# Issuing each load of a streaming kernel only when the load six places ahead has landed, and three places ahead for the last eight

## The chip, the cores and the metric

The kernel runs on 8 cores of one Trainium2 chip, as one launch. Each core computes 32 of the 256 positions of the output. The metric is the device time of the slowest core in microseconds, 400.07 us before the change (median of three runs).

## The reference

One decoder block over 16 meta tokens and 256 positions of width 2048: a mixer of pooling and causal convolution between an input and an output projection, then a product-key memory (PEER) of 16384 experts. For every position and each of 8 heads, 16 experts are chosen by a query; a row of `down` gives each expert's hidden value, a row of `up` is added with that weight.

```python
hn = rms_norm(h, mix_norm_g[l])
proj = hn @ w_in[l]
...
h = h + jnp.concatenate([ya, yb], axis=-1) @ w_out[l]
h = h + peer_ffn(rms_norm(h, ffn_norm_g[l]), peer_wq[l], peer_keys[l], peer_down[l], peer_up[l])
...
    q = (xn @ wq).reshape(B, T, PEER_HEADS, 2, PEER_HALF)
    ...
    top_score, pos = lax.top_k(cand_score, PEER_TOPK)
    gate = jax.nn.softmax(top_score, axis=-1).astype(xn.dtype)
    ...
        u = jnp.take(down, ib, axis=0)
        hidden = jnp.einsum("rd,rhkd->rhk", xb, u)
        act = gb * jax.nn.gelu(hidden, approximate=False)
        v = jnp.take(up, ib, axis=0)
        return jnp.einsum("rhk,rhkd->rd", act, v)
```

## The kernel before

Every core has 32 positions and needs all weights, so its work is a stream of loads of 128 rows of 8 KB (1.049 MB each) from HBM into a ring of 16 places in SBUF (`RING`, the tiles `ring0` to `ring15`). There are 124 of them.

Loads 0 to 59 are weight chunks of four matrices (`ORDER`: input projection, output projection, the convolution's pointwise product, queries). SP issues them in a loop at L308 to L311. Before load n it waits until load n-16 has been used (`wait_freed`, on `chunk_used`, which PE raises after the four products of a chunk, `products`, L577). Between them SP issues `pool_w` (L317), `keys` (L319) and, when the weights are out, the final gain `fg` (L322).

Loads 60 to 91 are the 32 *down* tiles: tile i holds, for 128 pairs of a position and a head, the chosen row of `down`. POOL issues them as indirect DMAs (L412), from the loop over `GATHERS`. Tiles 0 to 15 need the indices of the first four heads (`index_ready` 1), tiles 16 to 31 those of the rest. DVE multiplies each tile by the normalised positions and sums (`dot`, L1050), which frees the place (`hidden_ready`).

Loads 92 to 123 are the 32 *up* tiles, issued by POOL too (L408). Ahead of every four tiles POOL computes their indices in five small instructions (`aim`, L368 to L382), in which rows that a later tile holds again are skipped. PE adds each tile's rows into PSUM with its weights (`apply`, L819 and L822), nine of them between other products, the other 22 whole ones after the last `merge`, near 358 us. That frees the place (`up_used`). The last up tile is loaded in four quarters of 512 columns (L403), so that PE can start on each when it has landed (L850). Then follow the sum of squares, the final norm and the store.

Nothing but the order of the code on each queue and the places of the ring sets when a load goes out. A load has landed when its semaphore has risen by 16, one from each of the core's 16 DMA engines. `wait_loaded` is the wait for that, used by PE and DVE ahead of their work on a place:

```python
def wait_loaded(engine, load):
    if load < CHUNKS:
        engine.wait_ge(s_ring[load % RING], 16 * (load // RING + 1))
    else:
        engine.wait_ge(s_rows[load % RING], 16 * ((load - CHUNKS) // RING + 1))
```

Of the kernel before, what the change touches and what calls it, by code (L numbers as in the profile page):

```python
# [48 lines left out]
OUT0, PW0, OUT2, WQ0 = AT["out", 0, 0], AT["pw", 0, 0], AT["out", 0, 2], AT["wq", 0, 0]  # L49
WQ1 = AT["wq", 2, 0]  # L50
RING = 16
LAST_ROW = {"in": 3, "out": 3, "pw": 1, "wq": 3}


BLOCKS = 2
BLOCK_HEADS = HEADS // BLOCKS
TILES = BLOCKS * TOPK
PIECES = 4
PIECE = COLS // PIECES
HEAD = (PIECES - 1) * PIECE  # L60
SHARE = 384
EARLY_TILES = 2
BATCH = 4
HALF = TILES // 2
EXPERTS = NKEYS * NKEYS
SLOTS = TILES * P
SPLIT = 2 * COLS
# [55 lines left out]
def bass_hymba_peer_block(nc, hT_d, weights_d, pool_w_d, down_d, up_d, keys_d, vec_d, grow_d, fg_d, out_d):  # L123
# [13 lines left out]

    ring = [place(f"ring{slot}", [P, CHUNK])[0] for slot in range(RING)]
    xrep, o_xrep = place("xrep", [P, D])
# [94 lines left out]

    s_ring = [sem(f"ring_loaded{s}") for s in range(RING)]
    s_rows = [sem(f"rows_gathered{s}") for s in range(RING)]
    s_quarter = [[sem(f"quarter_gathered{q}_{b}") for b in range(4)] for q in range(QUARTERED)]
# [47 lines left out]
# [6 lines that stand above are left out]
    def wait_freed(engine, load):  # L291

        if load < CHUNKS:
            engine.wait_ge(chunk_used, load + 1)
        else:
            is_up, tile = GATHERS[load - CHUNKS]
            engine.wait_ge(up_used if is_up else hidden_ready, tile + 1)
# [6 lines left out]
    @block.sync  # L304
    def _(sp):
        sp.dma_start(hT[:], hT_d).then_inc(s_hT, 16)
        sp.dma_start(vec[:], vec_d).then_inc(s_vec, 16)
        for load in range(CHUNKS):  # L308
            if load >= RING:
                wait_freed(sp, load - RING)  # L310
            sp.dma_start(ring[load % RING][:, :], weights_d[load]).then_inc(s_ring[load % RING], 16)  # L311
            if load == 0:
                sp.dma_start(grow[:], grow_d).then_inc(s_grow, 16)
            if load == RING:

                sp.wait_ge(sq_sum_ready, 2)
                sp.dma_start(pool_w[:], pool_w_d).then_inc(s_pool_w, 16)  # L317
            if load == WQ1:
                sp.dma_start(keys[:], keys_d).then_inc(s_keys, 16)  # L319

        sp.wait_ge(xrep_step, 1)
        sp.dma_start(fg[:], fg_d).then_inc(s_fg, 16)  # L322
        sp.wait_ge(final, 1)
        sp.dma_start(out_d[:, 0:SHARE], out_sb[:, 0:SHARE]).then_inc(s_out, 16)
        sp.wait_ge(s_out, 16)
# [3 lines left out]
    def _(pool):  # L329
# [55 lines left out]
        for n, (is_up, i) in enumerate(GATHERS):  # L385
            load, quartered = CHUNKS + n, i - (TILES - QUARTERED)
            if not is_up and i % TOPK == 0:
                pool.wait_ge(index_ready, i // TOPK + 1)
            if is_up and i == 0:
                nc.gpsimd.tensor_copy(index_f[:], index[:]).then_inc(index_f_ready, 1)  # L390
            if is_up and i % BATCH == 0:
                aim(i // BATCH)
            if is_up and quartered >= 0:
                for b in range(4):
                    nc.gpsimd.tensor_scalar(index_4[:, quartered, b:b + 1], index_up[:, i:i + 1], 4.0, float(b),
                                            ALU.mult, ALU.add).then_inc(index_4_ready, 1)
            wait_freed(pool, load - RING)
            rows = ring[load % RING]
            if is_up and quartered >= 0:

                pool.wait_ge(index_4_ready, 4)
                for b in range(4):
                    nc.gpsimd.indirect_dma_start(  # L403
                        rows[:, b * COLS:(b + 1) * COLS], None, up_d.rearrange("n (b c) -> (n b) c", b=4),
                        bass.IndirectOffsetOnAxis(ap=index_4[:, quartered, b:b + 1], axis=0),
                        bounds_check=bound_4, oob_is_err=False).then_inc(s_quarter[quartered][b], 16)
            elif is_up:
                nc.gpsimd.indirect_dma_start(  # L408
                    rows[:, :], None, up_d, bass.IndirectOffsetOnAxis(ap=index_up[:, i:i + 1], axis=0),
                    bounds_check=bound, oob_is_err=False).then_inc(s_rows[load % RING], 16)  # L410
            else:
                nc.gpsimd.indirect_dma_start(  # L412
                    rows[:, :], None, down_d,
                    bass.IndirectOffsetOnAxis(ap=index[:, i:i + 1], axis=0)).then_inc(s_rows[load % RING], 16)
# [145 lines left out]
    def _(pe):  # L560
# [9 lines left out]
        def products(c, bank, stationary, k0):  # L570
# [4 lines left out]
            for k in range(4):  # L575
                part = k * width % P
                m = matmul(ps[part:part + width, bank, :], stationary[:, k0 + k, :],  # L577
                           ring[c % RING][:, k * COLS:(k + 1) * COLS], start=(r == 0 and k * width < P),
                           stop=(r == LAST_ROW[matrix] and (k + 1) * width + P > 4 * width))
            m.then_inc(chunk_used, 1)  # L580
# [606 lines left out]
```

## Time and profile before

| | us |
|---|---|
| median of 3 runs (399.55 to 400.16) | 400.07 |
| the profiled execution's own time | 399.79 |
| its span, core 3, the slowest | 398.2 |
| spans of the eight cores | 394.8 to 398.2 |

The profile holds one execution. A span runs from a core's first to its last instruction. The rows below are of core 3, with times in us from the start of its span. PE is the matrix engine, DVE the vector engine, ACT the scalar engine, POOL the engine that issues the gathers, SP the one that issues the weights. "DMA share" is the mean busy share of the core's 16 DMA engines. SPq is SP's queue while it is taken up by an issue.

### The profile page before, as it was taken

The numbers are of one execution on the slowest core, as the hardware profiler recorded it, in microseconds if no ns is written. First come the engines' busy times: TensorE is split into PE (matmuls) and PEld (weight loads), VectorE is DVE, ScalarE is ACT, GpSimd is POOL, SyncE is SP. The second block draws the span as 40 slices with busy tenths as digits, with TensorE's granted clock in tenths as the row PEclk, the third lists the DMA queues.
The fourth block names the chain that finished last, engine by engine and source line by source line (L and its number), as shares of the span: only waits on it lengthen the run. The fifth ranks groups of instructions, "written<-read, shape, count | busy, mean of one in ns | idle before, by whom it ended". The sixth has DMA issues, their size and how long they took to land.

```text
span 398.2 us, 5636 instructions; the slowest of 8 cores (394.8 to 398.2 us)
## 1 busy us (share of the span) xinstructions
PE 292.7 (74%) x1918; PEld 109.3 (27%) x1918; DVE 138.6 (35%) x230; ACT 116.4 (29%) x237; POOL 123.2 (31%) x140
## 2 busy tenths in 40 slices
PE   0897675888859675667545275888999988989864
PEld 0232222245323111024014031111222434355433
DVE  2400724600100021205221869999998110011001
ACT  2020201001500112010101015888988645440001
POOL 0000000024000000000585017889898644524700
PEclk9999998899675599556555655999999969987995
DMA  7999999999999999999999999999999999999981
GB/s 190 336 341 335 332 348 341 340 340 342 329 352 332 339 347 340 324 346 340 345 337 337 333 338 346 328 341 344 331 329 332 336 346 322 345 339 337 328 291 41
DMA packets 18927, 129.61 MB, mean 325 GB/s; under 512 B 2599, under 2 KB 2983, under 8 KB 3367
## 3 DMA queue, kind: packets, MB, share of 16 engines
q1 hardware_dynamic: 9364, 65.92, 49.0%
q0 software_dynamic: 9392, 63.26, 47.1%
q8 instruction: 17, 0.28, 0.3%
q10 hardware_dynamic: 144, 0.07, 0.1%
q14 instruction: 10, 0.08, 0.1%
HBM read 132.83 MB, written 0.26 MB: 334 GB/s over the span
## 4 chain that ended last, share of the span: by engine, by line
SPq 31%; DMA 23%; PE 22%; DVE 10%; issue 8%; ACT 3%; POOL 1%; DVEq 0%; ACTq 0%; POOLq 0%
SPq L311 29%; DMA ring<-in_weights 18%; DVE ring L1050 7%; PE ps L798 6%; PE ps L781 5%; DMA ring<-in_up,index_up 5%; ACT same L536 3%; PE ps L819 3%; PE ps L809 2%; PE ps L577 1%; PE ps L822 1%; PE ps L651 1%; PE ps L762 1%; POOL ring L408 1%; DVE onehot L1100 1%
## 5 line engine op out<-in xcount | busy, mean ns | idle before, releaser
L412 POOL DMA_INDIRECT ring<-in_down,index x32 | 50.9, 1592 | 126.2 <-PE ps L577 95.3
L536 ACT ACTIVATE same<-ps,small 128x1024 f32<-128x1024 f32 (+7 forms) x80 | 76.5, 962 | 39.3 <-PE ps L781 31.8
L1050 DVE SCALAR_TENSOR_TENSOR ring<-ring,xrep 128x2048 f32<-128x2048 f32 x32 | 71.4, 2288 | 14.0 <-DMA ring<-in_down,index 12.0
L577 PE MATMUL ps<-ring,hg 128*64 128x512 f32 x192 | 50.5, 650 | 28.1 <-DMA ring<-in_weights 27.9
L798 PE MATMUL ps<-same,spread 128*32 128x512 f32 (+3 forms) x288 | 50.3, 591 | 3.7 <-DVE spread L1059 3.7
L781 PE MATMUL ps<-onehot 96*128 96x512 bf16 (+3 forms) x144 | 44.8, 394 | 10.6 <-ACT same L536 9.2
L408 POOL DMA_INDIRECT ring<-in_up,index_up x31 | 38.0, 1226 | 23.7 <-PE ps L822 12.8
L577 PE MATMUL ps<-ring,xg 128*32 128x512 f32 x128 | 28.5, 965 | 22.2 <-DMA ring<-in_weights 22.2
L819 PE MATMUL ps<-ring,spread 128*32 128x384 f32 x248 | 36.2, 554 | 5.7 <-DMA ring<-in_up,index_up 4.2
L577 PE MATMUL ps<-ring,mix 128*32 128x512 f32 x128 | 24.6, 858 | 8.8 <-DMA ring<-in_weights 8.8
L577 PEld LDWEIGHTS ps<-ring,hg 128*64 128x64 f32 x192 | 14.3, 146 | 57.7 <-issue 57.5
L348 POOL TENSOR_TENSOR sum_a<-xp 128x126 f32<-128x126 f32 x4 | 1.6, 394 | 87.1 <-ACT xp L430 87.1
L781 PEld LDWEIGHTS ps<-onehot 96*128 96x128 bf16 x144 | 11.5, 101 | 52.5 <-issue 51.4
L822 PE MATMUL ps<-ring,spread 128*32 128x128 f32 x248 | 19.8, 300 | 0.7 <-issue 0.7
L426 ACT ACTIVATE y_in<-ps,small 128x512 f32<-128x512 f32 x6 | 4.1, 688 | 53.3 <-PE ps L577 53.3
L822 PEld LDWEIGHTS ps<-ring,spread 128*32 128x32 f32 x248 | 12.4, 123 | 15.2 <-issue 13.8
L798 PEld LDWEIGHTS ps<-same,spread 128*32 128x32 f32 x288 | 9.2, 110 | 26.0 <-issue 25.2
L577 PEld LDWEIGHTS ps<-ring,xg 128*32 128x32 f32 x128 | 4.3, 136 | 42.2 <-issue 42.1
L536 ACT ACTIVATION_READ_ACCUMULATOR same<-ps,small 128x1 f32 x80 | 15.7, 197 | 0.0
L1065 DVE COPY extra_sb<-ps 128x512 f32<-128x512 f32 x2 | 1.4, 692 | 38.7 <-PE ps L798 38.7
L877 DVE TENSOR_TENSOR glu<-ps,sig 128x256 f32<-128x256 f32 x2 | 0.8, 425 | 36.6 <-ACT sig L436 36.6
L463 ACT ACTIVATE y_q<-ps,small 128x512 f32<-128x512 f32 x4 | 2.8, 688 | 36.0 <-PE ps L577 28.7
(168 smaller groups left out, 276.5 us busy)
## 6 DMA issues: line engine op xcount, KB each, us to landing
ring<-in_weights SPq DMA_DIRECT2D x60, 1024.0 KB, 33.4
pool_w<-in_pool_w SPq DMA_DIRECT2D x1, 1024.0 KB, 33.2
keys<-in_keys SPq DMA_DIRECT2D x1, 1024.0 KB, 34.6
hT<-in_hT SPq DMA_DIRECT2D x1, 512.0 KB, 5.8
ring<-in_down,index POOLq DMA_INDIRECT x32, 32.3
ring<-in_up,index_up POOLq DMA_INDIRECT x31, 18.8
out<-out_sb SPq DMA_DIRECT2D x1, 192.0 KB, 2.1
vec<-in_vec SPq DMA_DIRECT2D x1, 160.0 KB, 6.2
```

The lines of the kernel that those rows point to most:

```text
L311: sp.dma_start(ring[load % RING][:, :], weights_d[load]).then_inc(s_ring[load % RING], 16)
L408: nc.gpsimd.indirect_dma_start(rows[:, :], None, up_d, bass.IndirectOffsetOnAxis(ap=index_up[:, i:i + 1], axis=0), bounds_check=bound, oob ...
L412: nc.gpsimd.indirect_dma_start(rows[:, :], None, down_d, bass.IndirectOffsetOnAxis(ap=index[:, i:i + 1], axis=0)).then_inc(s_rows[load % R ...
L426: nc.scalar.activation(y_in[:, n % 2, :], ps[:, B_IN[n % 2], :], ACT.Copy, scale=rstd1).then_inc(in_kept, 1)
L536: nc.scalar.activation(same[n % len(same)][:, lo - h * SPLIT:hi - h * SPLIT], seen.rearrange("p a c -> p (a c)")[:, lo - h * SPLIT:hi - h ...
L577: m = matmul(ps[part:part + width, bank, :], stationary[:, k0 + k, :], ring[c % RING][:, k * COLS:(k + 1) * COLS], start=(r == 0 and k * w ...
L781: m = matmul(ps[:, B_SAME[u % 2] + cb % 2, first - cb * COLS:COLS], onehot[0:DIGIT_ROWS, i * P:(i + 1) * P], onehot[0:DIGIT_ROWS, first:(c ...
L798: m = matmul(ps[part:part + OWN, B_EXTRA[cb // 4], first - cb * COLS:COLS], spread[:, i, :], same[n % len(same)][:, first - h * SPLIT:(cb ...
L809: m = matmul(ps[:, j // 4, j % 4 * OWN:(j % 4 + 1) * OWN], extra_sb[rows, half, j % 4 * P:(j % 4 + 1) * P], ident[rows, rows], start=True, ...
L819: matmul(ps[b * OWN:(b + 1) * OWN, B_UP[0], 0:HEAD], spread[:, i, :], rows[:, b, 0:PIECES - 1, :], start=False, stop=False)
L822: m = matmul(ps[b * OWN:(b + 1) * OWN, B_UP[1], 0:PIECE], spread[:, i, :], rows[:, b, PIECES - 1, :], start=False, stop=False)
L1050: v_.scalar_tensor_tensor(out=rows, in0=rows, scalar=1.0, in1=xrep[:], op0=ALU.mult, op1=ALU.mult, accum_out=hidden[:, i:i + 1]).then_inc( ...
```

## The change

Ahead of every weight chunk from the seventh on, SP also waits until the chunk six places ahead has landed in full. Ahead of every gather POOL does the same with the load six places ahead in the stream of 124 (for the first six gathers that is a weight chunk), and for up tiles 24 to 31 with the load three places ahead. The ring, the order of the issues and all else stay.

```diff
+AHEAD, AHEAD_LAST = 6, 3
...
+CLOSING = 8
...
         for load in range(CHUNKS):
             if load >= RING:
                 wait_freed(sp, load - RING)
+            if load >= AHEAD:
+                wait_loaded(sp, load - AHEAD)
             sp.dma_start(ring[load % RING][:, :], weights_d[load]).then_inc(s_ring[load % RING], 16)
...
             wait_freed(pool, load - RING)
+            wait_loaded(pool, load - (AHEAD_LAST if is_up and i >= TILES - CLOSING else AHEAD))
             rows = ring[load % RING]
```

SP's queue before, around the first use of a place for the second time (`ring_43` is place 0, `ring_44` place 1, and so on; in brackets the semaphores waited for):

```order
L311 DMA ring_58<-in_weights 128x2048
L311 DMA ring_43<-in_weights 128x2048 [waits chunk_used]
L317 DMA pool_w<-in_pool_w 128x2048 [waits sq_sum_ready]
L311 DMA ring_44<-in_weights 128x2048 [waits chunk_used]
L311 DMA ring_45<-in_weights 128x2048 [waits chunk_used]
```

The same stretch of SP's queue now:

```order
L315 DMA ring_58<-in_weights 128x2048 [waits ring_loaded9]
L315 DMA ring_43<-in_weights 128x2048 [waits chunk_used,ring_loaded10]
L321 DMA pool_w<-in_pool_w 128x2048 [waits sq_sum_ready]
L315 DMA ring_44<-in_weights 128x2048 [waits chunk_used,ring_loaded11]
L315 DMA ring_45<-in_weights 128x2048 [waits chunk_used,ring_loaded12]
```

Nothing has moved; each load has a landing to wait for as well, that of the place six before its own.

POOL's queue before, from the indices of the last four up tiles to its end:

```order
L368 TENSOR_TENSOR later_122<-later 128x8 [waits same_kept]
L371 TENSOR_TENSOR skip<-later_122 128x4 [waits index_up_step]
L374 TENSOR_SCALAR skip<-skip 128x4 [waits index_up_step]
L379 TENSOR_TENSOR skip<-skip,index_f 128x4 [waits index_up_step]
L382 CAST index_up<-skip 128x4 [waits index_up_step]
L408 DMA ring_51<-in_up,index_up 128x2048 [waits index_up_step,up_used]
L408 DMA ring_52<-in_up,index_up 128x2048 [waits up_used]
L408 DMA ring_53<-in_up,index_up 128x2048 [waits up_used]
L395 TENSOR_SCALAR index_110<-index_up 128x1 x4
L403 DMA ring_54<-in_up,index_110 128x512 [waits up_used,index_4_ready]
L403 DMA ring_54<-in_up,index_110 128x512 x3
```

The same now:

```order
L372 TENSOR_TENSOR later_122<-later 128x8 [waits same_kept]
L375 TENSOR_TENSOR skip<-later_122 128x4 [waits index_up_step]
L378 TENSOR_SCALAR skip<-skip 128x4 [waits index_up_step]
L383 TENSOR_TENSOR skip<-skip,index_f 128x4 [waits index_up_step]
L386 CAST index_up<-skip 128x4 [waits index_up_step]
L413 DMA ring_51<-in_up,index_up 128x2048 [waits index_up_step,up_used,rows_gathered5]
L413 DMA ring_52<-in_up,index_up 128x2048 [waits up_used,rows_gathered6]
L413 DMA ring_53<-in_up,index_up 128x2048 [waits up_used,rows_gathered7]
L399 TENSOR_SCALAR index_110<-index_up 128x1 x4
L408 DMA ring_54<-in_up,index_110 128x512 [waits up_used,rows_gathered8,index_4_ready]
L408 DMA ring_54<-in_up,index_110 128x512 x3
```

Here too only waits are added: gather place 8 (up tile 28, three before the last tile 31) ahead of tile 31, and of its four quarters the first alone waits.

## Rows read from the trace of the kernel before

**Rows 1.** The page: each engine's busy time.
```profile
PE 292.7 (74%) x1918; PEld 109.3 (27%) x1918; DVE 138.6 (35%) x230; ACT 116.4 (29%) x237; POOL 123.2 (31%) x140
```

**Rows 2.** Table of stretches: from:to, length, busy us of each engine, PEclk, DMA share, GB/s.
```profile
8.00:60.00 52.00, 39.31 (x162) 13.92 (x162) 15.92 (x19) 7.16 (x12) 0.00 (x0) 1.00 1.00 338
...
190.00:210.00 20.00, 11.21 (x48) 2.75 (x48) 5.71 (x8) 0.89 (x3) 14.10 (x13) 0.50 1.00 340
...
360.00:376.00 16.00, 14.95 (x224) 8.55 (x217) 0.00 (x0) 0.00 (x0) 10.14 (x18) 0.91 0.99 334
...
384.00:386.00 2.00, 0.32 (x12) 0.06 (x4) 0.00 (x0) 0.00 (x0) 0.00 (x0) 1.00 0.96 293
386.00:388.00 2.00, 1.36 (x16) 0.73 (x16) 0.00 (x0) 0.00 (x0) 0.00 (x0) 0.73 0.65 246
388.00:390.00 2.00, 1.04 (x16) 0.30 (x12) 0.00 (x0) 0.00 (x0) 0.00 (x0) 0.50 0.16 66
390.00:392.00 2.00, 2.00 (x36) 1.58 (x32) 0.00 (x0) 0.00 (x0) 0.00 (x0) 0.50 0.04 16
```

**Rows 3.** The waits of PE: who waited for whom, us in total, times, longest.
```profile
PE ps L577 <- DMA ring<-in_weights: 64.2, 41, 11.2
```

**Rows 4.** DMA issues: what, queue, operation, number, KB each, median us from issue to landing.
```profile
ring<-in_weights SPq DMA_DIRECT2D x60, 1024.0 KB, 33.4
...
hT<-in_hT SPq DMA_DIRECT2D x1, 512.0 KB, 5.8
ring<-in_down,index POOLq DMA_INDIRECT x32, 32.3
ring<-in_up,index_up POOLq DMA_INDIRECT x31, 18.8
out<-out_sb SPq DMA_DIRECT2D x1, 192.0 KB, 2.1
```

**Rows 5.** SP's issues of weights: duration in ns, least, median and most.
```profile
L311 SPq DMA_DIRECT2D ring<-in_weights x60: 345/2699/5362, 2.0 to 168.1; - x60
```

**Rows 6.** The chain that ended last: start, us, what; weights' end and kernel's end.
```profile
168.08 38.32 DMA ring<-in_weights
...
370.33 18.85 DMA ring<-in_up,index_up
389.32 1.50 PE ps L819 x8
390.82 0.43 PE ps L822 x8
391.25 1.31 PE ps L850 x24
```

**Rows 7.** The last tile's four quarters (L403): from issue to landing.
```profile
DMA to landing us min/median/max: 14.7/15.7/16.7
```

**Rows 8.** POOL in order of time: start, us, instruction, in brackets the idle time before.
```profile
192.66 1.18 POOL L412 DMA_INDIRECT ring<-in_down,index  x1 [95.06 <-PE ps L577]
...
291.54 1.94 POOL L408 DMA_INDIRECT ring<-in_up,index_up  x1 [0.27 <-issue]
...
302.84 2.30 POOL L408 DMA_INDIRECT ring<-in_up,index_up  x1 [0.85 <-POOL index_up L382]
...
351.29 1.10 POOL L408 DMA_INDIRECT ring<-in_up,index_up  x1 [0.84 <-POOL index_up L382]
360.74 0.99 POOL L408 DMA_INDIRECT ring<-in_up,index_up  x1 [8.35 <-PE ps L822]
...
370.33 0.99 POOL L408 DMA_INDIRECT ring<-in_up,index_up  x1 [0.27 <-issue]
...
377.01 0.99 POOL L403 DMA_INDIRECT ring<-in_up,index  x1 [0.27 <-issue]
```

**Rows 9.** PE in order of time at up tiles 28 and 29.
```profile
383.25 0.85 PE L819 MATMUL ps<-ring,spread 128*32 128x384 f32 x8 [0.96 <-DMA ring<-in_up,index_up]
...
386.64 1.28 PE L819 MATMUL ps<-ring,spread 128*32 128x384 f32 x8 [2.32 <-DMA ring<-in_up,index_up]
```

## The prediction

> **What bounds the kernel now.** I read the page's shares first. No compute engine fills the span: PE is busy for 74% of it, DVE, ACT and POOL for about a third each [rows 1]. Next the table of stretches, for its last two columns (busy share of the 16 DMA engines, and GB/s). In an early, a middle and a late stretch before 376 us the share is 0.99 or 1.00 and the rate 334 to 340 GB/s, whatever the compute engines do [rows 2]. So the transfers set the pace from end to end. A full load is 128 rows of 8 KB, 1.049 MB, and at 338 GB/s one lands every 1.049/0.338 = 3.10 us. Third, the waits and issues: PE stood 64.2 us at its weight products for weights [rows 3], and a weight chunk lands 33.4 us after its issue [rows 4]. That is 33.4/3.10 = 10.8 chunks in flight. SP is not waiting for a semaphore there: its issue instruction takes 2.7 us at the median, 0.35 at the least [rows 5], so the queue is full and holds SP back. A down gather lands after 32.3 us (10 in flight), an up gather after 18.8 us (6) [rows 4].
>
> Last the end. In the table the DMA share falls from 0.96 to 0.65, 0.16 and 0.04 in the four stretches of 2 us from 384 on [rows 2]: the 16 engines do not run out together. I read the first as dry at about 386 and the last at about 391.5, a **lead** of some 5.5 us of the fastest over the slowest. A tile counts as landed when the slowest engine has its part. The chain of waits says the same: the last whole up tile lands 18.85 us after 370.33, at 389.2, PE applies it from 389.32, and the quarters of the very last from 391.25 [rows 6]. The last quarter, issued at 377.01, lands at the least 14.7 us later, at 391.7 [rows 7, 8]. What follows takes 6.5 us to the end of the span at 398.2.
>
> **The change, part by part.** It removes nothing, adds 54 waits on SP and 64 on POOL (the four quarter issues share one), and moves no instruction past another on its queue. What it can change is when issues go out, and so how far the engines run apart.
>
> *Six ahead, weights.* Chunk n now goes out when n-6 has landed, with five others still under way: 5 x 3.10 = 15.5 us of work for the slowest engine, and 15.5 - 5.5 = 10 us for the fastest. Against that stands what an issue needs before its bytes flow. No row shows that alone; I bound it by the two ends of the trace. The store of 192 KB takes 2.1 us [rows 4], of which 0.192/0.338 = 0.6 are bytes: 1.5 us. The first load, 512 KB, takes 5.8 us, less 1.5 for its bytes: 4.3 us. Even 4.3 is under 10, so no engine runs dry. **Cost 0.** Queued behind the waiting SP stand pool_w, keys and the final gain; they keep their place in the order, and all go out with their neighbours. SP's 2.7 us per issue goes away and a wait for a landing takes its place; that is the same time under another name, since both follow the landings. PE's 64.2 us of waits for weights stay: the cover is the transfer itself.
>
> *Six ahead, gathers.* The last weight chunk lands at 206.4 (168.08 + 38.32 [rows 6]), which holds the sixth down gather to 206.4, where it now goes at 198.9 (192.66 [rows 8] and five steps of about 1.25 us). The five before it wait for earlier chunks, are in the queues by then, and cover 5 x 3.10 = 15.5 us from when the weights run out; the stretch 190 to 210 has share 1.00 at 340 GB/s now [rows 2] and keeps it. For up tiles POOL also computes indices between issues. The fourth up issue, now 291.54, moves to the landing of down tile 29, about 206.4 + 29 x 3.10 = 296; the five index instructions behind it move with it, and the fifth up issue goes from 302.84 to at most 307.3 [rows 8]. Up tiles 0 to 3 are under way then, due until some 315 at the slowest engine and 309.5 at the fastest. 307.3 plus 2.3 us of issue plus 1.5 is 311: here a leading engine might stand for 1 to 2 us, while the lagging engines have work. Cost 0 for the tile that counts, which is the slowest engine's; bound +0.5.
>
> *Three ahead, the last eight.* From the landings that PE shows (tile 28 at 383.2, 29 at 386.6 [rows 9]) I count back by 3.10: tile 21 lands at 361.4. So tile 24 goes out at 361.4, not 351.29; tile 25 at 364.5, not 360.74, where it had waited 8.35 us for PE to free its place; tile 30 at 380, not 370.33; the first quarter at 383.2 and the last 3 x 1.26 us later, at 387, not 377.01 [rows 8]. At each issue two tiles, 6.2 us, are left for the slowest engine; for the leading one 6.2 - 5.5 = 0.7. The issue itself takes 1.0, and bytes flow 1.5 to 4.3 us from its start. So the leading engines stand for 0.8 to 3.6 us at 361, and after that their lead is 2 to 4.7 us instead of 5.5.
>
> What is that worth? Divide rate by busy engines in the table. Before the end 338/16 = 21.1 GB/s for each; at 388 to 390 it is 66/(16 x 0.16) = 25.8, and at 390 to 392 about the same [rows 2]. A lagging engine is 1.22 times as fast while the others stand. It gets that time at 361 now, but loses it at the end, since the others finish later there. The lead that is taken out is paid at one place or the other: 0.22 x 0.8 to 3.6 us is won, 0.2 to 0.8 us, and some of it is given back. I take **-0.3 us**, about half of the middle of that, since the stretch 386 to 388 (share 0.65, 246 GB/s) shows that bandwidth is lost when more than three engines stand. The lower bound is perfect balance: after 386 there remain 2 x (246 + 66 + 16) = 656 KB, 1.9 us at 338 GB/s, so all would be there at 387.9 and not 391.4: -3.5 us. The upper bound is the last quarter: issued at 387, it lands 1.5 to 4.3 us later plus 0.8 for 262 KB, at 389.3 to 392.1, 0.4 later than now at worst; and if the closing loads also take 4.3 us to start, the chain issue to landing repeats at (1.0 + 4.3 + 65.5/25.8 = 2.5)/3 = 2.6 us per tile, under 3.10. A start of over 5.8 us would break it.
>
> The Trainium skill, page "DMA: Bandwidth & Descriptors", section "Rules for kernel authors", speaks against the change: issue a transfer early and wait for its semaphore late, so that its fixed cost is overlapped. Its section on one DMA through GpSimd puts that cost at about 2.0 us, mostly completion; by that as an estimate the leading engines would stand for about 1.3 us at 361, inside my bounds, and the sum would stay at -0.3.
>
> **Sum.** The profiled execution took 399.79 us (span 398.2 and 1.6 around it). 0 + 0 - 0.3 gives 399.5; the median of the three runs is 0.28 above the profiled one. I say **399.7**. A measurement of this kernel can tell about 0.2%, 0.8 us, from no change.
>
> **The rivals.** *Faster: the skew is really taken out.* If the engine that lags is slow through contention alone, every stop of the leading engines lets it catch up and total bandwidth holds: the end comes up to 3.5 us sooner, and PE, which follows the landings with 1.9 us per tile (1.50 + 0.43 [rows 6]) at a granted clock of 0.50 [rows 2], gives back a little. Half to all of it is -1.5 to -3.2: 398.6 to 396.9, at 397.9 in the middle. For it speaks the slow fading at the end; against it that more than three idle engines (16 - 338/25.8 = 3) lose bandwidth, at 361 as at the end.
>
> *Slower: the closing gate starves the engines.* The place is POOL from tile 24 on; the price is the time by which a round trip, landing seen, 1.0 us of issue, start and bytes, exceeds the three tiles of 9.3 us, or for the leading engines the 0.7 us left. It decides when a start under load takes over 5.8 us (then all engines stand, not the leading alone). At 6.7 us a tile takes (1.0 + 6.7 + 2.5)/3 = 3.4 us, 0.3 more than 3.10, for each of eight tiles: +2.4 us, 402.1 from 399.7. For it speaks that the one load issued into an empty queue took 4.3 us, without other traffic beside it; against it the 1.5 of the store.
>
> *Depth itself changes the rate.* No row shows six in flight for long. If all 370 us ran 0.5% off, it would be 2 us either way: 397.7 or 401.7. In the opening stretch the queue was still filling and the rate was 338, as later [rows 2], which speaks against it.
>
> **How the numbers follow.** No change 0.40, the skew taken out 0.31, the closing gate starving 0.17, depth faster 0.06, depth slower 0.06. So faster 0.37, same 0.40, slower 0.23. The no-change case has its own range 399.0 to 400.5. Over all, 396.6 (the far end of the faster rival, less a little) to 402.4 takes in the slower cases too and leaves only the far ends out.
>
> **What would show it.** Right: weights land about 18 us after issue where they took 33, down gathers about 18, closing up tiles about 9; DMA share still 0.99 or more from 8 to 360; a dip around 361 to 366; the fade at the end shorter and steeper; SP's issues at 0.4 us. Wrong: a share under 0.98 anywhere in 8 to 360; last landing more than 1 us off 391.7; PE's wait for weights off 64 us by more than 2.

## The result and the profile after

The changed kernel took 404.26 us at the median (403.21 to 405.49, six runs), the kernel before 399.9 us beside it (399.23 to 400.92). The ratio is 1.0104, with an interval of 1.0085 to 1.0123: **slower by 1.0%, 4.2 us** by the ratio (the two medians lie 4.4 apart). The forecast was 399.7 us and no change, the range 396.6 to 402.4. The profiled execution took 405.49 us, and its slowest core, core 4, has a span of 403.9 us.

The page of the kernel after: the slices of the span and the issues with their time to landing.

```profile
PE 296.2 (73%) x1918; PEld 109.3 (27%) x1918; DVE 139.1 (34%) x230; ACT 116.6 (29%) x237; POOL 117.2 (29%) x140
...
DMA  7999999999999999999999999999968999997994
GB/s 213 322 342 338 337 338 342 339 342 339 327 347 342 335 343 344 330 348 336 330 341 338 323 343 330 324 342 338 341 211 274 299 327 346 338 346 276 278 319 126
...
ring<-in_weights SPq DMA_DIRECT2D x60, 1024.0 KB, 19.0
...
ring<-in_down,index POOLq DMA_INDIRECT x32, 17.4
ring<-in_up,index_up POOLq DMA_INDIRECT x31, 13.1
```

The engines were busy for nearly the same time as before [rows 1]. The times to landing fell as the change says they should: 19.0, 17.4 and 13.1 us, from 33.4, 32.3 and 18.8 [rows 4]. What is new is two holes in the row GB/s. A slice is 403.9/40 = 10.1 us long; the 30th and 31st slice (293 to 313 us) hold 211 and 274 GB/s, the 37th and 38th (364 to 384) 276 and 278. Before there was only the fade at the end.

The table of stretches of core 4 after, columns as in [rows 2]:

```profile
8.00:60.00 52.00, 40.21 (x162) 13.91 (x162) 13.67 (x15) 5.88 (x10) 0.00 (x0) 1.00 1.00 334
190.00:210.00 20.00, 8.73 (x40) 1.15 (x40) 4.16 (x7) 0.95 (x3) 5.31 (x6) 0.51 0.99 337
280.00:300.00 20.00, 19.11 (x103) 4.62 (x104) 19.13 (x22) 17.40 (x35) 15.18 (x9) 1.00 0.91 314
300.00:320.00 20.00, 18.39 (x117) 6.51 (x117) 8.08 (x15) 13.18 (x29) 14.22 (x20) 0.92 0.80 250
...
360.00:380.00 20.00, 12.74 (x180) 5.67 (x176) 0.00 (x0) 0.00 (x0) 5.63 (x10) 0.79 0.86 284
...
394.00:396.00 2.00, 0.95 (x8) 0.46 (x12) 0.00 (x0) 0.00 (x0) 1.14 (x2) 0.50 0.95 270
396.00:398.00 2.00, 2.00 (x32) 1.27 (x28) 0.00 (x0) 0.00 (x0) 0.00 (x0) 0.50 0.53 179
398.00:400.00 2.00, 1.63 (x20) 0.85 (x15) 0.71 (x2) 0.87 (x4) 0.00 (x0) 0.81 0.04 8
```

Up to 280 the transfers run nearly as before (means over the eight cores: 339 GB/s against 340 from 60 to 190, 334 against 338 from 240 to 260). From 280 to 320 the share is 0.91 and 0.80, and from 360 to 380 it is 0.86; the same two stretches of core 3 before:

```profile
300.00:320.00 20.00, 18.40 (x115) 6.45 (x110) 9.23 (x17) 13.52 (x30) 14.29 (x20) 0.97 0.98 335
...
360.00:380.00 20.00, 17.82 (x248) 9.48 (x244) 0.00 (x0) 0.00 (x0) 11.88 (x19) 0.92 1.00 332
```

The fade is shorter after: share 0.95, 0.53, 0.04, where it was 0.96, 0.65, 0.16, 0.04 [rows 2].

So that no single core decides, I take the mean of the GB/s column over the eight cores. From 240 to 360 the rate after is below that of before by 4, 3, 15, 47, 4 and -8 GB/s in the six stretches of 20 us. That sums to 65 x 20 us = 1.3 MB, or 3.8 us at 338 GB/s. (The first two terms lie before the hole and make 0.4 us of it.) From 360 to 380 it is 294 against 334, another 0.8 MB or 2.4 us. At 380 the stream is thus 6.2 us late and at the end 4.2: the steeper fade gives back some 2.0 of the closing loads' 2.4. **By this balance, of one execution of each kernel, the first hole is 3.8 us and the closing loads about 0.4 net.** The experiments below test it.

**What makes the first hole** stands in POOL's order of time. First before, core 3, from the last down gather to the first up gather:

```profile
272.81 1.94 POOL L412 DMA_INDIRECT ring<-in_down,index  x1 [0.27 <-issue]
274.76 1.46 POOL L390 CAST index_f<-index 128x32 f32<-128x32 uint32 x1
276.20 0.19 POOL L368 TENSOR_TENSOR later<-later 128x8 f32<-128x8 f32 x1
...
284.20 2.29 POOL L408 DMA_INDIRECT ring<-in_up,index_up  x1 [0.85 <-POOL index_up L382]
```

And after, core 4:

```profile
282.64 0.99 POOL L417 DMA_INDIRECT ring<-in_down,index  x1 [1.22 <-DMA ring<-in_down,index]
285.94 2.58 POOL L417 DMA_INDIRECT ring<-in_down,index  x1 [2.32 <-ACT same L541]
288.53 1.47 POOL L394 CAST index_f<-index 128x32 f32<-128x32 uint32 x1
289.97 2.23 POOL L372 TENSOR_TENSOR later<-later 128x8 f32<-128x8 f32 x1
...
297.22 2.15 POOL L386 CAST index_up<-skip 128x4 uint32<-128x4 f32 x1
300.29 1.11 POOL L413 DMA_INDIRECT ring<-in_up,index_up  x1 [0.92 <-POOL index_up L386]
...
310.75 1.11 POOL L413 DMA_INDIRECT ring<-in_up,index_up  x1 [1.22 <-issue]
```

Down gather 31 went out at 272.81 and now at 285.94. Behind it on POOL stand a cast and the five index instructions of the first four up tiles, so nothing is issued for 11.4 us before and for 14.3 us now. (The profile puts the end of the wait at 285.94 down to ACT; the landing that released it is that of down 25, at 267.69 + 17.49 = 285.2 in the chain that ended last.) The landings of the 16 engines show whether their queues last that long. The table has core 4 in both kernels, with the times at which the first and the last of its engines had their part of a load:

| load | before | after |
|---|---|---|
| last down gather (down 31) issued | 269.67 | 285.94 |
| its parts landed, first and last engine | 295.0 and 304.4 | 297.6 and 303.3 |
| first up gather (up 0) issued | 283.20 | 300.29 |
| its parts landed, first and last engine | 297.7 and 306.9 | 304.1 and 306.1 |
| parts of up 4 landed | 307.8 and 315.2 | 315.5 and 320.5 |

When the pause began, the queues held 34.7 us of work for the slowest engine before, and 25.3 for the fastest. Now they hold six gathers, 17.4 us for the slowest and 11.7 for the fastest, which is less than the pause of 14.3. And the first part of up 0 lands 3.8 us after its issue. So 6.5 us lie between the first parts of down 31 and up 0, where a load takes 3.1: the leading engine stands for some 3 us, I estimate. For the slowest it is 2.8 us, so it does not stand. Its part of up 0 even lands 0.8 us sooner than before; but its part of up 4 lands 5.3 us later.

**The second hole**, POOL after, core 4, from tile 24 on:

```profile
367.40 1.10 POOL L413 DMA_INDIRECT ring<-in_up,index_up  x1 [8.63 <-DMA ring<-in_up,index_up]
...
387.65 0.99 POOL L413 DMA_INDIRECT ring<-in_up,index_up  x1 [3.75 <-DMA ring<-in_up,index_up]
...
394.45 1.00 POOL L408 DMA_INDIRECT ring<-in_up,index  x1 [0.30 <-issue]
```

Each closing gather waits for a landing. The chain that ended last, after, shows what three of them cost:

```profile
350.32 16.30 DMA ring<-in_up,index_up
...
367.40 7.03 DMA ring<-in_up,index_up
...
375.19 11.70 DMA ring<-in_up,index_up
...
387.65 7.27 DMA ring<-in_up,index_up
...
395.05 1.50 PE ps L824 x8
396.56 0.43 PE ps L827 x8
396.99 1.54 PE ps L855 x24
```

From a landing to the issue that it releases pass 0.8 us (350.32 + 16.30 = 366.62, then 367.40), and the three gathers of this chain that go into the thinned queues land after 7.0 to 11.7 us. The chain now goes through POOL three times in the last 40 us; before, one gather of 18.85 us covered that end [rows 6].

### The profile page after: what moved, and what is told of

It reads as the page before. It is cut to its first block, busy times and chain, and to the rows that moved or that the text cites. A ratio compares the mean times of both kernels' runs of the same rounds, so it can differ in the third digit from the quotient of the medians.

```text
span 403.9 us, 5754 instructions; the slowest of 8 cores (398.9 to 403.9 us)
## 1 busy us (share of the span) xinstructions
PE 296.2 (73%) x1918; PEld 109.3 (27%) x1918; DVE 139.1 (34%) x230; ACT 116.6 (29%) x237; POOL 117.2 (29%) x140
## 4 chain that ended last, share of the span: by engine, by line
DMA 83%; POOL 7%; issue 6%; SPq 1%; PE 1%; POOLq 0%; ACT 0%; DVE 0%; DVEq 0%; ACTq 0%
DMA ring<-in_weights 50%; DMA ring<-in_up,index_up 17%; DMA ring<-in_down,index 16%; POOL ring L413 2%; POOL ring L417 2%; SPq L315 1%; POOL later L372 1%; POOL index_up L386 1%; POOL skip L375 1%; POOL skip L383 1%; PE ps L855 0%; PE ps L824 0%; POOL index_f L394 0%; POOL skip L378 0%; PE ps L861 0%
## 5 line engine op out<-in xcount | busy, mean ns | idle before, releaser
L417 POOL DMA_INDIRECT ring<-in_down,index x32 | 52.8, 1649 | 137.5 <-issue 98.2
L1055 DVE SCALAR_TENSOR_TENSOR ring<-ring,xrep 128x2048 f32<-128x2048 f32 x32 | 71.6, 2284 | 17.4 <-DMA ring<-in_down,index 17.4
L824 PE MATMUL ps<-ring,spread 128*32 128x384 f32 x248 | 38.5, 630 | 13.9 <-DMA ring<-in_up,index_up 13.9
L413 POOL DMA_INDIRECT ring<-in_up,index_up x31 | 34.7, 1118 | 42.8 <-DMA ring<-in_up,index_up 28.3
L582 PE MATMUL ps<-ring,xg 128*32 128x512 f32 x128 | 27.2, 918 | 25.3 <-DMA ring<-in_weights 25.3
L582 PE MATMUL ps<-ring,mix 128*32 128x512 f32 x128 | 23.0, 808 | 10.6 <-DMA ring<-in_weights 10.6
L827 PE MATMUL ps<-ring,spread 128*32 128x128 f32 x248 | 18.7, 330 | 0.0
L827 PEld LDWEIGHTS ps<-ring,spread 128*32 128x32 f32 x248 | 11.9, 136 | 18.4 <-issue 17.6
L824 PEld LDWEIGHTS ps<-ring,spread 128*32 128x32 f32 x248 | 8.9, 127 | 20.2 <-issue 19.5
## 6 DMA issues: line engine op xcount, KB each, us to landing
ring<-in_down,index POOLq DMA_INDIRECT x32, 17.4
ring<-in_up,index_up POOLq DMA_INDIRECT x31, 13.1
```

Of the source, the lines that this page charges most:

```text
L413: nc.gpsimd.indirect_dma_start(rows[:, :], None, up_d, bass.IndirectOffsetOnAxis(ap=index_up[:, i:i + 1], axis=0), bounds_check=bound, oob ...
L417: nc.gpsimd.indirect_dma_start(rows[:, :], None, down_d, bass.IndirectOffsetOnAxis(ap=index[:, i:i + 1], axis=0)).then_inc(s_rows[load % R ...
L824: matmul(ps[b * OWN:(b + 1) * OWN, B_UP[0], 0:HEAD], spread[:, i, :], rows[:, b, 0:PIECES - 1, :], start=False, stop=False)
L827: m = matmul(ps[b * OWN:(b + 1) * OWN, B_UP[1], 0:PIECE], spread[:, i, :], rows[:, b, PIECES - 1, :], start=False, stop=False)
L1055: v_.scalar_tensor_tensor(out=rows, in0=rows, scalar=1.0, in1=xrep[:], op0=ALU.mult, op1=ALU.mult, accum_out=hidden[:, i:i + 1]).then_inc( ...
```

## The experiments

They ran on other chips, on which the kernel before took 405.9 to 406.6 us. So I compare ratios, each against the kernel before on the same chip, with 95% intervals; why these chips are slower I do not know. The columns: when the last down gather and the first up gather were issued, and the rates of the two stretches, all of them means over the eight cores of the profiled execution.

| kernel | ratio (interval) | last down | first up | GB/s 300-320 | GB/s 360-380 |
|---|---|---|---|---|---|
| before | 1 | 269.0 | 281.7 | 333 | 334 |
| the change | 1.0104 (1.0085 to 1.0123) | 284.3 | 296.2 | 286 | 294 |
| after_again | 1.0125 (1.0079 to 1.0171) | 289.2 | 300.0 | 284 | 301 |
| weights_only | 0.9997 (0.9971 to 1.0024) | 273.0 | 285.5 | 328 | 335 |
| six_everywhere | 1.0105 (1.0067 to 1.0143) | 288.0 | 300.2 | 289 | 334 |
| closing_only | 1.0034 (1.0007 to 1.0062) | 272.3 | 284.7 | 331 | 268 |
| indices_early | 1.0039 (1.0014 to 1.0065) | 292.5 | 295.7 | 306 | 292 |
| down_only | 1.0070 (1.0043 to 1.0098) | 289.1 | 299.0 | 297 | 334 |
| up_only | 1.0057 (1.0027 to 1.0087) | 272.5 | 291.5 | 313 | 282 |
| last_downs_free | 1.0061 (1.0030 to 1.0092) | 283.5 | 295.7 | 309 | 287 |
| evened_then_free | 1.0045 (1.0022 to 1.0068) | 271.7 | 284.2 | 329 | 274 |
| closing_four | 1.0009 (0.9982 to 1.0036) | 272.1 | 284.6 | 333 | 309 |
| up_six_only | 1.0042 (1.0017 to 1.0068) | 272.4 | 291.9 | 305 | 332 |
| down_nine | 1.0021 (0.9994 to 1.0048) | 278.8 | 292.3 | 317 | 334 |
| downs_0_to_25 | 1.0027 (1.0008 to 1.0047) | 284.1 | 296.6 | 305 | 333 |
| ups_from_8 | 0.9997 (0.9979 to 1.0015) | 273.3 | 285.7 | 330 | 331 |
| six_but_handover | 1.0042 (1.0020 to 1.0064) | 283.4 | 296.1 | 312 | 332 |

The row of before is from the first chip; on the slower ones the kernels that leave the handover from down to up alone issue their first up gather at 284 to 286, and that is their mark.

### Which part of the change costs: weights, gathers, closing loads

**weights_only** keeps the wait on SP and drops those on POOL. From the changed kernel:

```diff
-            wait_loaded(pool, load - (AHEAD_LAST if is_up and i >= TILES - CLOSING else AHEAD))
```

> SP's waits for the weight chunk six ahead are kept, POOL has none of the new waits. Theory (the loss is a hole between the down and the up gathers, where the indices of the first up tiles stand behind held-back down gathers, and a second one at the closing tiles): no hole can arise here, 399.9 us within 0.8, rate 338 GB/s from 60 to 190 us. Rival (six loads in flight are too few for the rate, or SP's waits delay the weights): about half of the 4.4 us is here, 402 us, and PE's wait for weights grows by 2 us or more.

Measured: 0.9997. SP's issues of weights in weights_only, core 7, columns as in [rows 5]:

```profile
L315 SPq DMA_DIRECT2D ring<-in_weights x60: 327/328/758, 2.0 to 187.5; - x60
```

An issue takes 0.33 us now, and the time is the same: the 54 waits on SP cost nothing that an interval of 0.3% either way shows. The rate from 60 to 190 us is 334 GB/s on the mean of the cores, where closing_only, which has none of these waits, has 335 on the same chip. PE's wait for weights, by which the rival was to show, is 74.6 us on core 7 but 62.3 to 66.7 on the seven others; in closing_only it is 64.6 to 73.5, so it does not tell the two apart.

**six_everywhere** has six ahead for the closing loads too:

```diff
-AHEAD, AHEAD_LAST = 6, 3
+AHEAD, AHEAD_LAST = 6, 6
```

> The last eight up tiles wait six places ahead too, not three. Theory with two holes: the second, worth about 3 us of transfer on the slowest core but partly given back by a short fade at the end, goes: 402 to 403 us, DMA rate 335 or more from 350 to 380 us, 8 us between first and last engine at the end again. Rival (the closing wait is the whole loss): 399.9. Rival (the closing wait is a gain that the first hole hides): 405 or more.

Measured: 1.0105, as much as the whole change, with the first hole (289 GB/s) and without the second (334). The rate came out as expected, the time did not: 402 to 403 us would have been 1.005 to 1.008. Taking the second hole away won nothing that can be measured, and the first is the loss.

**closing_only** has the waits of up tiles 24 to 31 alone, three ahead:

```diff
-            wait_loaded(pool, load - (AHEAD_LAST if is_up and i >= TILES - CLOSING else AHEAD))
+            if is_up and i >= TILES - CLOSING:
+                wait_loaded(pool, load - AHEAD_LAST)
```

> Only up tiles 24 to 31 wait, three places ahead; nothing else does. Theory with two holes: no hole near 300 us, one near 362 and 375; 401 to 402 us. Rival (closing wait is the whole loss): 404. Rival (it pays by evening out the engines): 397 to 399.

Measured: 1.0034, 1.4 us, as expected, with the second hole (268) and without the first (331). Stretches of its slowest core, core 1:

```profile
360.00:380.00 20.00, 17.22 (x276) 9.47 (x274) 1.38 (x2) 0.00 (x0) 4.71 (x7) 0.91 0.80 263
...
398.00:400.00 2.00, 2.00 (x36) 1.50 (x28) 0.00 (x0) 0.00 (x0) 0.00 (x0) 0.50 0.54 148
400.00:402.00 2.00, 1.52 (x15) 0.96 (x12) 0.80 (x2) 0.95 (x4) 0.00 (x0) 0.50 0.03 8
```

The engines are dry by 400, after a last stretch of share 0.54, and their lead is nearly gone: between the first and the last of the 16 engines' landings of the last quarter lie 0.6 to 1.8 us on the eight cores, where it was 4.9 to 8.4 us before the change. But the share of 0.80 from 360 to 380 costs, against the 334 of before, (334 - 263) x 20 us = 1.4 MB, 4.2 us on this core, more than the fade gives back.

**after_again** is the changed kernel once more, for its size on such a chip.

> The change as it is, once more, as the base for the three runs beside it. Every theory: ratio 1.008 to 1.013 to the kernel before.

Measured: 1.0125. **down_only** and **up_only** each keep one half of POOL's waits:

```diff
+            if not is_up:                       # down_only
+                wait_loaded(pool, load - AHEAD)
...
+            if is_up:                           # up_only
+                wait_loaded(pool, load - (AHEAD_LAST if i >= TILES - CLOSING else AHEAD))
```

> Of the new waits only those ahead of the 32 down gathers stay, six places ahead. Theory (a held-back last down gather moves the index instructions of the first up tiles, and these the first up gather): first up gather 10 us or more later than before, the rate between 300 and 320 us under 290 GB/s, ratio 1.006 to 1.012, most of the loss of the change. Rival (the waits on up tiles cost it): 1.000 to 1.003.

> Only the waits ahead of the up gathers stay, six ahead and three for the last eight. Theory: the first up gather is late by the wait for down tile 26 alone, 2 to 4 us, no hole near 300; the closing tiles cost what they cost alone, 1.003: ratio 1.001 to 1.006. Rival (the up waits carry the loss): 1.008 or more.

Measured: 1.0070 and 1.0057. Both ratios are in their ranges, two signs are not: down_only's rate from 300 to 320 is 297 and not under 290 (the core shown below is one of its lowest), and up_only's first up gather comes about 6 us late and not 2 to 4, with a hole (313) where none was expected. With the weights' 0.9997 the parts add up to 1.0124, beside 1.0125 for the whole, though the intervals would allow them to be 0.5% apart. POOL of down_only in order of time, core 3, at the handover:

```profile
289.56 2.14 POOL L416 DMA_INDIRECT ring<-in_down,index  x1 [0.54 <-ACT same L540]
...
301.44 3.00 POOL L412 DMA_INDIRECT ring<-in_up,index_up  x1 [0.85 <-POOL index_up L384]
```

And its stretch behind that:

```profile
300.00:320.00 20.00, 18.38 (x115) 6.18 (x114) 10.03 (x18) 13.83 (x30) 14.61 (x20) 1.00 0.86 272
```

So the down waits alone make the late first up gather and a hole behind it. **up_six_only** splits up_only once more, with all 32 ups six ahead:

```diff
-                wait_loaded(pool, load - (AHEAD_LAST if i >= TILES - CLOSING else AHEAD))
+                wait_loaded(pool, load - AHEAD)
```

> Only the 32 up gathers wait, all six ahead. Of the 1.0057 that the up waits cost together, theory puts 1.0034 on three ahead and the rest on up tiles 0 to 3, whose issues and the index instructions behind them come 5 us later: 1.001 to 1.004, first up gather near 290, fifth near 309. Rival (six ahead on up tiles costs nothing): 1.000.

Measured: 1.0042, at the upper end of what was expected, with the hole at 300 to 320 (305) alone. So the ups' waits cost at the same place. POOL of up_only in order of time, core 6:

```profile
284.13 2.06 POOL L384 CAST index_up<-skip 128x4 uint32<-128x4 f32 x1
292.32 1.92 POOL L412 DMA_INDIRECT ring<-in_up,index_up  x1 [6.12 <-DMA ring<-in_down,index]
```

The indices are ready at 286.2, and the first up gather waits 6.12 us more for down 26 to land. The second group of index instructions then stands behind the fourth such gather.

### Is it the handover?

The theory: the cost comes from what stands in order behind the waits near the change from down to up, not from six in flight as such. The rival: six in flight is too few wherever gathers are issued. **ups_from_8** puts six ahead on 24 of the 32 ups, and none at the handover:

```diff
+            if is_up and i >= 8:
+                wait_loaded(pool, load - AHEAD)
```

> Only up tiles 8 to 31 wait, all six places ahead. Theory (the loss of 1.0042 with all 32 is at tiles 0 to 7, in the stretch where POOL's index instructions are slow): 0.999 to 1.001, 330 GB/s from 300 to 320 us. Rival (spread over the up tiles): 1.003.

Measured: 0.9997, rates 330 and 331, as expected. Six ahead is enough for the later ups. With up_six_only beside it, the waits of ups 0 to 7 are worth 0.45%, give or take 0.3.

**downs_0_to_25** leaves out the last six of down_only's waits; **last_downs_free** does the same in the whole change; **six_but_handover** has SP's waits, downs 0 to 25 and ups 8 to 31, all six ahead:

```diff
+            if not is_up and i < 26:             # downs_0_to_25
+                wait_loaded(pool, load - AHEAD)
...
+            if is_up or i < 26:                  # last_downs_free
+                wait_loaded(pool, load - (AHEAD_LAST if is_up and i >= TILES - CLOSING else AHEAD))
...
+            if (i >= 8) if is_up else (i < 26):  # six_but_handover
+                wait_loaded(pool, load - AHEAD)
```

> All waits of the change stay but those of down tiles 26 to 31, which go out as their places come free. Theory: the index instructions start some 8 us sooner, the first up gather is issued within 4 us of the time of before, the hole between 300 and 320 us goes (330 GB/s or more), and the ratio falls from 1.010 to 1.002 to 1.006. Rival (six in flight is too little wherever POOL computes indices): 1.008 or more, the hole stays.

> Only down tiles 0 to 25 wait, six places ahead; 26 to 31 and all else are free. Theory (six in flight is enough, except that POOL's index instructions stand behind the last down gathers): 0.999 to 1.002, where all 32 gave 1.007, and 325 GB/s or more from 300 to 320 us. Rival (six ahead on gathers costs wherever it stands): 1.004 to 1.006, the share of 26 in 32.

> The change with six ahead everywhere, SP's waits too, but without the waits of down tiles 26 to 31 and up tiles 0 to 7, and without three ahead at the end. Theory: 0.999 to 1.002, so that 14 waits of 118 carry the 1.0105 of six everywhere. Rival (the loss is spread over the waits): 1.006 or more.

Measured: 1.0061, 1.0027 and 1.0042. Each stands below the kernel that it was cut from (1.0125, 1.0070, and 1.0105 for six_everywhere), but the loss is not gone. downs_0_to_25 and six_but_handover were to come to 0.999 to 1.002, and last_downs_free was to have its first up gather within 4 us of the time of before and 330 GB/s behind it; it has 295.7 and 309. So the narrow form of the theory, that 14 waits at the handover carry it all, fell, and the rival's numbers did not come either (1.006 or more for six_but_handover, 1.004 to 1.006 for downs_0_to_25). POOL's rows in order of time show what is left. six_but_handover, core 6:

```profile
275.90 1.91 POOL L418 DMA_INDIRECT ring<-in_down,index  x1 [0.31 <-issue]
...
287.43 1.91 POOL L418 DMA_INDIRECT ring<-in_down,index  x1 [0.30 <-issue]
289.34 1.47 POOL L394 CAST index_f<-index 128x32 f32<-128x32 uint32 x1
...
299.09 2.39 POOL L414 DMA_INDIRECT ring<-in_up,index_up  x1 [0.85 <-POOL index_up L386]
```

Once past its last wait, POOL issues back to back, but each issue takes 2.2 us here, and it was held for so long by then that its last down gather goes out at 287.4 and not at some 273. It does not catch up, so the pause of 11.7 us still starts late. Taking the waits off the last six alone comes too late, since the delay was built up before them.

**indices_early** keeps every wait of the change and moves the cast ahead of down 21 and the five index instructions ahead of downs 25, 26, 28, 29 and 31:

```diff
+        EARLY = {25: 0, 26: 1, 28: 2, 29: 3, 31: 4}
...
-            if is_up and i == 0:
+            if not is_up and i == 21:
...
+            if not is_up and i in EARLY:
+                aim_step(0, EARLY[i])
```

> All waits of the change are kept; the cast and the five index instructions for up tiles 0 to 3 go out one by one between down gathers 21 to 31 and no longer all behind the last one. Theory: the first up gather is issued near 289 us and not at 300, the stretch 300 to 320 is at 330 GB/s or more, and the time falls by 2 to 3 us, to 401 to 402. Rival (the hole near 300 comes from the depth of six itself, and not from what stands behind the waits on POOL): the rate there stays under 300 and the time at 404.

Measured: 1.0039, in the expected range and a third of the change's loss, though the rate came to 306 only and not to the 330 expected, and the first up gather at 295.7 and not near 289. The pause between the two gathers fell from 12.0 to 3.1 us, while the last down gather moved back to 292.5, since the index instructions now delay the down gathers. It is the one run that leaves every wait in place and takes the work from behind them, and two thirds of the loss go.

**down_nine** is down_only with a depth of nine:

```diff
-AHEAD, AHEAD_LAST = 6, 3
+AHEAD, AHEAD_LAST = 9, 3
```

> Only the 32 down gathers wait, nine places ahead and not six. Theory (the loss is the transfer that is left in the queues when POOL has worked off the index instructions behind the last down gather): three more tiles in flight are 9.3 us more, the hole of down_only goes, ratio 0.999 to 1.001 where six gave 1.007. Rival (a wait for a landing ahead of each gather costs whatever the depth): 1.004 or more.

Measured: 1.0021 beside down_only's 1.0070, and 317 GB/s from 300 to 320 beside 297. It lies between what the theory (0.999 to 1.001) and the rival (1.004 or more) had said. Three more in flight buy back most of the loss. Read down the table, the kernels whose only loss is at the handover line up: first up gather at 285 and ratio 1.000, at 292 and 1.002 to 1.004, at 296 to 297 and 1.003 to 1.004, at 299 to 300 and 1.007 to 1.010.

### What evening out the engines is worth

**closing_four** is closing_only with `AHEAD_LAST = 4`. **evened_then_free** gates tiles 24 to 27 alone, three ahead, and leaves the last four free, so that the engines meet and then run out under a full queue:

```diff
+            if is_up and 24 <= i < 28:
+                wait_loaded(pool, load - AHEAD_LAST)
```

> Only up tiles 24 to 31 wait, four places ahead. Theory (what the closing waits cost is the time in which the leading engines stand, and that is the lead over what is left in the queue): with one more tile in the queue the leading engines hardly stand, the rate from 360 to 380 us is 320 GB/s or more, the spread at the end some 5 us, ratio 0.998 to 1.001, under the 1.0034 of three. Rival (each wait costs by itself): 1.003.

> Only up tiles 24 to 27 wait, three places ahead; 28 to 31 go out as their places come free. If the closing waits pay by evening out the engines, and their loss is the thin queue at the very end (the quarters issued one by one into empty engines), this keeps the gain and drops the loss: last landing within 3 us over the engines, ratio 0.995 to 0.999. If evening out costs as much transfer as it saves: 1.000 to 1.003.

Measured: 1.0009 and 1.0045. Of closing_four the ratio was as expected, but its rate from 360 to 380 is 309 and not 320 or more, and its engines end 2.2 to 3.2 us apart and not 5. In evened_then_free the 16 landings of the last quarter lie within 1.4 to 3.2 us, so the engines were brought together, and yet the rate from 360 to 380 is 274 and the kernel 1.8 us slower. If evening out pays, 0.995 to 0.999 was expected: **this theory fell**, and the ratio lies even above the 1.000 to 1.003 for the case that it costs what it saves. What is won at the end is paid at least in full while the leading engines stand. At four ahead the hole is smaller (309) and the sum is zero within its interval.

The distance between the first and the last engine's part of a load, as a mean over loads and cores, tells more:

| us | 280 to 300 | 303 to 320 | 320 to 340 | 340 to 360 |
|---|---|---|---|---|
| before | 5.3 | 5.8 | 6.5 | 7.2 |
| the change | 4.9 | 2.4 | 4.4 | 5.9 |
| closing_only | 5.5 | 6.0 | 6.9 | 8.3 |

The first hole of the change takes half of the distance out, and some 40 us later it is back. A stop of the leading engines does not lastingly even them out.

No version beat the kernel before beyond its interval.

## Why the prediction was wrong

**Six ahead, weights: cost 0.** Right. 0.9997 alone; SP's issue took 0.33 us where it had taken 2.7 [rows 5], the rate from 60 to 190 stayed at 339 GB/s on the mean of the cores (340 before), and PE's waits after are what they were [rows 3]:

```profile
PE ps L582 <- DMA ring<-in_weights: 65.3, 42, 10.7
```

**Six ahead, gathers: cost 0, at most 0.5.** This is the step that failed: it cost 3.8 us of 4.2 by the balance of bytes, and six_everywhere, which has no other loss, stands at 1.0105. It counted what stands behind the fourth up gather, but not what stands behind the last down gather. By its own count of landings (206.4 + 3.10 for each down tile) down 25 lands at 283.9 and lets down 31 out there; the landing came at 285.2. From down 31's issue to the first up gather it had been 11.4 us, so the numbers at hand gave 295.3 for that gather, and it went out at 300.29. The step instead had up gathers 0 to 3 "under way" by 296, with only the fourth moved; the fourth went out at 306.89. At the fifth up gather, where it did look, it let the leading engine stand for 1 to 2 us by its lower bound for the start (1.5); with its upper one (4.3) it would have been some 4.

It also held that a standing leading engine costs nothing while the lagging ones have work, as the tile counts by its slowest engine. On core 4 the slowest engine's part of up 0 came at 306.1, no later than before (306.9), and its part of up 4 at 320.5 and not at 315.2. Within four tiles the stop of the leading engines had reached the landings of the slowest one. From 300 to 320 the share was 0.80, and all engines together moved 250 GB/s.

**Three ahead, the last eight: -0.3.** What it would do came out, what it would be worth did not. The leading engines stood, the spread at the last quarter fell from between 4.9 and 8.4 us to between 0.7 and 1.7, the fade was steeper, and the closing tiles landed after 7.0 to 11.7 us (about 9 was said). But by itself it costs 1.4 us (0.3 to 2.5) where I took -0.3, inside my bounds of -3.5 to +0.4 only at its lower end. What I mis-sized is the price of a stop: I took 0.8 to 3.6 us of the leading engines alone, paid back at 1.22 times the rate by the lagging. The measured hole is 20 us at 294 GB/s in place of 334. Two of its terms are now known: the 0.8 us from a landing to the issue that it releases stood at nothing in the sum, and the lead of 5.5 us was that of core 3, which ends 5.8 apart, where the eight cores end 4.9 to 8.4 apart. It is not one gate's price times eight: evened_then_free has four gates and the same hole (274, beside 268 with eight). How the rest splits is open. Within the whole change it is some 0.4 us by the balance of bytes, and six_everywhere beside after_again cannot tell it from zero.

**The rivals.** "The skew is really taken out" had its condition met and its gain refuted by evened_then_free. "The closing gate starves the engines" named a hole at the right place and, at 402.1, the right sign, but it is the smaller part. "Depth itself changes the rate" is refuted for six in flight by weights_only and ups_from_8. The rival that was missing: work in order behind the waiting instruction, at the handover.

**What would show it wrong** was well put: a share under 0.98 in 8 to 360 (0.80 from 300 to 320), and a last landing more than 1 us off 391.7 (PE has the last quarters from 396.99).

The page "DMA: Bandwidth & Descriptors" of the Trainium skill, section "Rules for kernel authors", has the rule that I had weighed against the change: issue a transfer early and wait for it late, so that its fixed cost is overlapped. The runs agree with its direction for the gathers, at 1.0070 for the downs, and are neutral for the weights, at 0.9997. What the late issue cost here was the pause of 14.3 us behind it, beside which the 3.8 us from an issue to its first landing are the smaller part.

**Still open.** How the loss of the gathers splits below 0.3%, as the intervals are that wide. Whether the first hole would close wholly with all waits kept, since indices_early moved the pause rather than removed it. And how much less the closing gates cost inside the whole change: they met a smaller lead there (5.9 us from 340 to 360, beside 8.3 in closing_only), but no run puts a price on that.

## What to carry to other kernels

Before a queue's loads are held back, list what else stands in order behind the held instruction on its engine, up to the next load: the depth in flight must cover that pause, the start of a transfer and the distance by which the DMA engines run apart, all at once. A depth that suffices in the steady stretch (six here) says nothing of the handovers. Waits far ahead of the pause count too, when they keep the engine from running ahead of the landings. And engines that finish at different times are not lost time by themselves: here, to bring them together cost at least the transfer that the leading ones would have made.

## What the runs showed of the hardware

Six loads of 1.049 MB in flight kept the 16 engines at 339 GB/s from 60 to 190 us (mean of the cores), where ten or eleven had kept 340.

POOL's small instructions took very different times from one group to the next. In the rows of POOL above, after, two such operations, on 128x8 and 128x4, take 2.23 and 2.15 us between 290 and 299, where DVE was busy for 19.13 of 20 us. The same ones in POOL's order of time after, core 4, some 10 us later:

```profile
307.90 0.21 POOL L372 TENSOR_TENSOR later<-later 128x8 f32<-128x8 f32 x1
...
309.34 0.19 POOL L386 CAST index_up<-skip 128x4 uint32<-128x4 f32 x1
```

So the pause at the handover is 11.4 to 14.3 us; with instructions as short as the later ones I estimate about 5 (2.9 from the first index instruction at 307.90 to the next gather, 1.5 for the cast, 1.0 for the issue). It is not so for each one: at 276.20, before, one took 0.19 us between issues of 1.94. DVE's products of two operands in SBUF fit as the cause, and no run took them away. The page "GPSIMD Engine Reference" of the Trainium skill, section "Specifications", states such a contention, for VectorE instructions with two SBUF inputs; the tenfold difference of these rows agrees with it.

The 16 engines of a core end 4.9 to 8.4 us apart after this stream, and 0.7 to 1.7 us apart after the eight gated loads of the change. After a stop in mid-stream they draw apart again, from 2.4 to 5.9 us within some 40 us.
